# Front stage reordered on all engines, with the shift row's add on GpSimd

**Profiler page.** How to read it: one execution, slowest core, us unless ns; L and a number is a source line. 1 busy time by engine, 2 the same in 40 slices (tenths; PEclk the granted TensorE clock), 3 DMA queues, 4 the chain that set the end, 5 groups by cost and what they waited for, 6 DMA issues and landing times.

```text
span 2884.4 us, 50860 instructions
## 1 busy us (share of the span) xinstructions
PE 2615.4 (91%) x11757; PEld 2006.4 (70%) x11758; DVE 1684.7 (58%) x3501; ACT 1051.5 (36%) x2195; POOL 867.7 (30%) x1109
## 2 busy tenths in 40 slices
PE   6898888888897955999999999999999999999986
PEld 1166655665675624788888877888788888888775
DVE  1017866865785645656556766766556455565455
ACT  1012222222211114545445555555445444554222
POOL 0022114234323233333332333333333333333223
PEclk9999989898997767999999999999999999999998
DMA  7970111011011304988778998989778867887553
GB/s 251 339 284 26 41 52 45 36 37 66 1 44 38 118 22 152 295 237 249 210 195 265 299 267 272 290 268 280 204 227 236 245 169 197 242 248 213 165 197 119
DMA packets 255823, 515.18 MB, mean 179 GB/s; under 512 B 22349, under 2 KB 156453, under 8 KB 255746
## 3 DMA queue, kind: packets, MB, share of 16 engines
q1 hardware_dynamic: 203602, 334.70, 33.4%
q0 software_dynamic: 52160, 179.75, 25.1%
HBM read 391.53 MB, written 123.57 MB: 179 GB/s over the span
## 4 chain that ended last, share of the span: by engine, by line
PE 68%; DVE 8%; POOL 8%; issue 7%; DMA 5%; ACT 2%; SPq 1%; ACTq 0%; POOLq 0%; DVEq 0%
PE zb L1524 32%; PE mx L1524 16%; PE tp L1537 5%; DVE mx L956 5%; PE zb L1358 4%; POOL list_d L547 4%; PE mx L1380 4%; PE zb L1322 3%; DMA b_big<-in_w_ada 2%; PE zb L1473 1%; DMA b_win<-hf_d 1%; PE ly L1571 1%; POOL b_pa L520 1%; DMA b_big<-in_w_ada_final 1%; DMA b_xres<-in_x_prompt 1%
## 5 line engine op out<-in xcount | busy, mean ns | idle before, releaser
L1524 PE MATMUL zb<-b_wh,b_xh 128*128 (+1 forms) x1448 | 582.2, 402 | 22.5 <-DVE b_wl L1207 20.1
L1524 PE MATMUL zb<-b_wh,b_xl 128*128 (+1 forms) x1448 | 568.4, 393 | 0.0
L1524 PE MATMUL zb<-b_wl,b_xh 128*128 (+1 forms) x1448 | 567.2, 392 | 0.0
L627 POOL DMA_INDIRECT acc_d<-b_ob,b_sidx x164 | 279.0, 1701 | 854.2 <-DMA acc_d<-b_ob,b_sidx 494.6
L1207 DVE TENSOR_TENSOR b_wl<-b_win,b_wh (+1 forms) x780 | 481.3, 686 | 86.5 <-ACT b_wh L829 86.5
L829 ACT CAST b_wh<-b_win (+1 forms) x780 | 420.7, 623 | 79.7 <-issue 67.9
L956 DVE SCALAR_TENSOR_TENSOR mx<-b_a_buf,b_wdw,mx 128x256 f32<-128x256 f32 x928 | 364.2, 484 | 0.0
L1358 PE MATMUL zb<-b_hT,b_win 128*128 128x256 f32 x1536 | 343.3, 386 | 1.0 <-DVE b_mrow L916 0.8
L1358 PEld LDWEIGHTS zb<-b_hT,b_win 128*128 128x128 f32 x1536 | 297.1, 194 | 46.3 <-ACT b_mixP L686 1.7
L1524 PEld LDWEIGHTS zb<-b_wh,b_xh 128*128 128x128 f32 x1448 | 273.0, 189 | 77.1 <-issue 25.2
L1524 PEld LDWEIGHTS zb<-b_wh,b_xl 128*128 128x128 f32 x1448 | 273.0, 189 | 58.6
(11 more groups left out here) (232 smaller groups left out, 2959.3 us busy)
## 6 DMA issues: line engine op xcount, KB each, us to landing
b_win<-in_w_gate SPq DMA_DIRECT2D x64, 1024.0 KB, 6.1
b_win<-in_w_up SPq DMA_DIRECT2D x64, 1024.0 KB, 12.2
b_win<-in_w_down SPq DMA_DIRECT2D x64, 1024.0 KB, 14.1
b_big<-in_w_ada SPq DMA_DIRECT2D x12, 2048.0 KB, 8.9
acc_d<-b_x1b SPq DMA_DIRECT2D x1, 9216.0 KB, 35.8
b_xin<-in_x_prompt SPq DMA_DIRECT2D x16, 512.0 KB, 3.3
b_big<-in_w_ada_final SPq DMA_DIRECT2D x4, 2048.0 KB, 7.9
b_xres<-in_x_prompt SPq DMA_DIRECT2D x16, 512.0 KB
```

The lines of the kernel that those rows point to most:

```text
L627: G.indirect_dma_start(acc_d, bass.IndirectOffsetOnAxis(ap=sidx[i][:, 0:1], axis=0), ob[i][:], None, compute_op=ALU.add).then_inc(S["scatb ...
L1524: last = M.matmul(o, lhs, rhs, start=(first and n == 0), stop=(final and n == len(terms) - 1))
```

**Timings so far.**

| what | value |
|---|---|
| time, median of three | 2895.93 us |
| profiled execution, its own time | 2886.16 us |
| its span | 2884.4 us |
| busy TensorE / VectorE / ScalarE / GpSimd | 2615.4 / 1684.7 / 1051.5 / 867.7 us |
| mean granted TensorE clock | 0.945 |
| scatters of one step begin at | 578.57, 680.50, 782.84, 882.24 us |

**Task.**

```python
sh1, sc1, g1, sh2, sc2, g2 = jnp.split(jax.nn.silu(c) @ w_ada + b_ada, 6, axis=-1)
h = modulate(rms_norm(x, g_mix), sh1, sc1)          # h * (1 + scale) + shift
z = h @ w_in                                        # u (512), v (512), gt (512)
d, new_pool = multi_scale_pool(u, pool_prev, prev_valid)   # trailing means of 2/4/8/16, minus u
pool_out = einsum(d, w_pool) * pool_scale
a = v * jax.nn.sigmoid(gt)
yc, new_conv = causal_depthwise_conv(a, conv_prev, w_dw, b_dw)   # 31 taps
conv_out = jax.nn.silu(layer_norm(yc) * ln_g + ln_b)
x = x + g1 * (concatenate([pool_out, conv_out]) @ w_out)
h2 = modulate(rms_norm(x, g_ffn), sh2, sc2)
idx, wts = route(h2, w_router, b_router)            # 8 of 64 experts
x = x + g2 * (routed_experts(h2, idx, wts, ...) + shared_expert(h2))
```

**Patch.** TensorE: the product with `w_out` is split into its pool half (`w_out_pool`) and its convolution half (`w_out_conv`), each by halves of 512 columns; the pool half of the first tile is issued around the transposes of the convolution's result, that of the second tile ahead of `h_T(i)`, and the logits of the first tile stand between the halves of the second tile's product. VectorE: the convolution runs two channel groups through all 31 taps and then the other two; the second tile's residual moves to the start of the next step, and its mean and scaling into the convolution, before taps 4 and 6; taking the new input into `a_buf` and scaling the input two steps ahead move behind the first tile's residual. GpSimd: the second tile's power comes first in the next step, ahead of the scatters; the first tile's comes last; behind each of these powers GpSimd adds `B2b` to `h2`, which VectorE did. ScalarE: squares and drains are ordered to match. `mix_filled` and `mix_drained` count halves. Core of the diff:

```diff
@@ -547,10 +547,20 @@
                     G.indirect_dma_start(list_d, bass.IndirectOffsetOnAxis(ap=rows[0:nt, j, k:k + 1], axis=0),
                                          tokid[0:nt, j:j + 1], None).then_inc(S["scat"][j], 16)
 
-        def step(s, has_in, has_next, has_post, has_scatter, first=False):
-            if has_next:
-                for j in range(TPS):
-                    power(st[:, 2 + j:3 + j], st[:, 4 + j:5 + j], S["xms"], xt.step(), S["xrs"])
+        def x_power():
+            for j in range(TPS):
+                power(st[:, 2 + j:3 + j], st[:, 4 + j:5 + j], S["xms"], xt.step(), S["xrs"])
+
+        def x1_power(i, nt=P):
+            power(st[:, 9:10], st[:, 10:11], S["x1_ms"], i + 1, S["x1_rs"], nt)
+            pool.wait_ge(S["h2_scaled"], i + 1)
+            G.tensor_tensor(h2[0:nt, :], h2[0:nt, :], B2b[0:nt, :], ALU.add).then_inc(S["h2_ready"], 1)
+
+        def step(s, has_in, has_next2, has_post, has_prev, has_scatter, first=False):
+            if has_prev:
+                x1_power(lt_i.now - 1)
+            if has_scatter:
+                scatter(s - 3)
             if has_in:
                 for j in range(CH):
                     amul(s, j, has_post)
@@ -562,27 +572,32 @@
             if has_in:
                 diff(s, CH - 1, first, has_post)
             z.step((CH if has_post else 0) + (ZC if has_in else 0) + (TPS if has_post else 0))
-            if has_scatter:
-                scatter(s - 3)
+            if has_next2:
+                x_power()
             if has_post:
-                for j in range(TPS):
-                    power(st[:, 9:10], st[:, 10:11], S["x1_ms"], lt_i.step(), S["x1_rs"])
-
-        for j in range(TPS):
-            power(st[:, 2 + j:3 + j], st[:, 4 + j:5 + j], S["xms"], xt.step(), S["xrs"])
+                x1_power(lt_i.now)
+                lt_i.step(TPS)
+
+        x_power()
         pool.wait_ge(S["const_in"], 128)
         pool.wait_ge(S["init_st"], 32)
-        step(0, True, True, False, False, first=True)
-        step(1, True, True, True, False)
-        step(2, True, True, True, False)
-        with rolled(pool, NSUP - 4, {z: CH + ZC + TPS, xt: TPS, lt_i: TPS}) as i:
-            step(i + 3, True, True, True, True)
-        step(NSUP - 1, True, False, True, True)
+        x_power()
+        step(0, True, True, False, False, False, first=True)
+        pool.wait_ge(S["bc_in"], 64)
+        step(1, True, True, True, False, False)
+        step(2, True, True, True, True, False)
+        with rolled(pool, NSUP - 5, {z: CH + ZC + TPS, xt: TPS, lt_i: TPS}) as i:
+            step(i + 3, True, True, True, True, True)
+        step(NSUP - 2, True, False, True, True, True)
+        step(NSUP - 1, True, False, True, True, True)
+        x1_power(lt_i.now - 1)
         power(st[:, 2:3], st[:, 4:5], S["xms"], xt.step(), S["xrs"], NS)
-        step(NSUP, False, False, True, True)
...
@@ -728,13 +743,12 @@
                 wait(act, S["w_ready"], routed)
             A.activation(sg_r[0:nt, j, :], ms[0:nt, 0:NE], ACT.Sigmoid).then_inc(S["lg_drained"], 1)
 
-        def step(s, has_in, has_next, has_post, has_late, first=False):
+        def step(s, has_in, has_next, has_next2, has_post, has_prev, has_late, first=False):
             i = ti.now
-            if has_next:
-                for j in range(TPS):
-                    x_square(j, s + 2)
             if has_post:
                 pool_drain()
+            if has_prev:
+                x1_square(i - 1)
             if has_in:
                 win_drain(s, first, 0)
             if has_late:
@@ -746,12 +760,15 @@
                 for j in range(TPS):
                     xt_drain(j)
             if has_post:
+                ln_drain(0)
+            if has_next2:
                 for j in range(TPS):
-                    ln_drain(j)
-                x1_square(0)
+                    x_square(j, s + 3)
+            if has_post:
+                ln_drain(1)
+                x1_square(i)
                 h_drain(i)
                 gate_sigmoid(i, 0, s - 1)
-                x1_square(1)
                 ti.step(TPS)
...
@@ -934,28 +957,35 @@
             dve.wait_ge(S["xrs"], n)
             V.tensor_scalar(xin[j][0:nt, :], xin[j][0:nt, :], st[0:nt, 4 + j:5 + j], None, ALU.mult).then_inc(S["xn_ready"], 1)
 
-        def conv(p, first):
+        def take(p, first):
 
             dve.wait_ge(S["a_ready"], CH * p + CH)
             if not first:
                 chain(V.tensor_copy(a_buf[:, :, 0:CONVB], a_buf[:, :, SUP:SUP + CONVB]))
             V.tensor_copy(a_buf[:, :, CONVB:CONVB + SUP], av[:]).then_inc(S["a_taken"], 1)
+
+        def conv(p, first, prev):
+
             dve.wait_ge(S["a_taken"], p + 1)
             if not first:
                 dve.wait_ge(S["ly_filled"], ti.now)
-            if not first:
-                dve.wait_ge(S["mix_drained"], ti.now)
-            for k in range(TAPS):
-                for c in range(CH):
-                    win_, sum_ = a_buf[:, c, k:k + SUP], mx[c // 2][:, (c % 2) * SUP:(c % 2 + 1) * SUP]
-                    if k == 0:
-                        ins = V.tensor_scalar(sum_, win_, wdw[:, c, 0:1], vecT[:, c:c + 1], ALU.mult, ALU.add)
-                    else:
-                        dve.wait_ge(S["conv_link"], cv.now - CH + 1)
-                        o = y[:, c, :] if k == TAPS - 1 else sum_
-                        ins = V.scalar_tensor_tensor(o, win_, wdw[:, c, k:k + 1], sum_, ALU.mult, ALU.add)
-                    ins.then_inc(S["conv_link"], 1)
-                    cv.step()
+                dve.wait_ge(S["mix_drained"], 2 * ti.now)
+            for n in range(2):
+                for k in range(TAPS):
+                    if prev is not None and n == 0 and k == 4:
+                        mixer_ms(prev)
+                    if prev is not None and n == 0 and k == 6:
+                        mixer_in(prev, False)
+                    for c in (2 * n, 2 * n + 1):
+                        win_, sum_ = a_buf[:, c, k:k + SUP], mx[n][:, (c % 2) * SUP:(c % 2 + 1) * SUP]
+                        if k == 0:
+                            ins = V.tensor_scalar(sum_, win_, wdw[:, c, 0:1], vecT[:, c:c + 1], ALU.mult, ALU.add)
...
@@ -967,26 +997,28 @@
             V.tensor_scalar(yn[0:nt, :], ly[0:nt, :], bn2[0:nt, 0:1], st[0:nt, 7:8], ALU.subtract, ALU.mult).then_inc(S["ly_drained"], 1)
 
         def residual(i, first, nt=P):
-            dve.wait_ge(S["mix_filled"], i + 1)
-            dve.wait_ge(S["xres_in"], 16 * i + 16)
             if not first:
                 dve.wait_ge(S["x1_st"], 16 * i)
             for n in range(2):
-                last = V.tensor_tensor(x1b[0:nt, n * 512:(n + 1) * 512], mx[n][0:nt, :], g1b[0:nt, n * 512:(n + 1) * 512], ALU.mult)
-            last.then_inc(S["mix_drained"], 1)
-            dve.wait_ge(S["mix_drained"], i + 1)
+                dve.wait_ge(S["mix_filled"], 2 * i + n + 1)
+                V.tensor_tensor(x1b[0:nt, n * 512:(n + 1) * 512], mx[n][0:nt, :], g1b[0:nt, n * 512:(n + 1) * 512],
+                                ALU.mult).then_inc(S["mix_drained"], 1)
+            dve.wait_ge(S["mix_drained"], 2 * i + 2)
+            dve.wait_ge(S["xres_in"], 16 * i + 16)
             V.tensor_tensor(x1b[0:nt, :], x1b[0:nt, :], xres[0:nt, :], ALU.add).then_inc(S["x1_ready"], 1)
 
-        def mixer_in(i, first, nt=P):
+        def mixer_ms(i, nt=P):
 
             dve.wait_ge(S["x1_sq"], i + 1)
             V.tensor_scalar(st[0:nt, 9:10], st[0:nt, 8:9], 1.0 / D, EPS, ALU.mult, ALU.add).then_inc(S["x1_ms"], 1)
+
+        def mixer_in(i, first, nt=P):
+
             dve.wait_ge(S["x1_rs"], i + 1)
             if not first:
                 dve.wait_ge(S["h2_st"], 16 * i)
                 dve.wait_ge(S["h_filled"], 2 * i)
-            chain(V.scalar_tensor_tensor(h2[0:nt, :], x1b[0:nt, :], st[0:nt, 10:11], A2b[0:nt, :], ALU.mult, ALU.mult))
-            V.tensor_tensor(h2[0:nt, :], h2[0:nt, :], B2b[0:nt, :], ALU.add).then_inc(S["h2_ready"], 1)
+            V.scalar_tensor_tensor(h2[0:nt, :], x1b[0:nt, :], st[0:nt, 10:11], A2b[0:nt, :], ALU.mult, ALU.mult).then_inc(S["h2_scaled"], 1)
 
         def route(lg, group, tiles=TPS, nt=P):
 
...
@@ -1051,28 +1083,37 @@
             for q in S["scat"]:
                 wait(dve, q, 16 * TOPK * group)
 
-        def step(s, has_next, has_post, has_late, kind=""):
-            if has_next:
+        def step(s, has_in, has_next2, has_prev, has_late, kind=""):
+            i, second = ti.now, kind == "second"
+            if has_prev:
+                residual(i - 1, False)
+            conv(s - 1, second, i - 1 if has_prev else None)
+            if second:
+                bcast(h2)
+                dve.wait_ge(S["zero_st"], 48)
+            for j in range(TPS):
+                norm(i + j)
+            if has_late:
+                route(i, s - 2)
+            residual(i, second)
+            if has_next2:
                 for j in range(TPS):
                     xn_ms(j)
```

(178 more changed lines are left out.)

**Forecast.** The prediction took a loop of hand-overs as the bound, with TensorE's 87 us a turn as floor once shortened. Seven turns give 105 us and the tail 8: 2896 - 113 is 2783 us, range 2750 to 2825.

**After the run.** Change in run time: -4.0%.

The changed kernel takes 2781.14 us (median of four, 2775.71 to 2782.06), beside 2895.84 us for the kernel before (median of four, 2889.28 to 2897.26); the ratio is 0.9604, with a 95% interval of 0.9585 to 0.9623. That is 115 us less, inside the predicted range and 2 us from the predicted time.

What follows compares the result with a forecast made beforehand.

Steps and rivals of the forecast that it cites:

- neither VectorE nor TensorE fills a turn: Front stage, repeating every 102 us: TensorE busy 87 us and VectorE 73 us, so the turn is a loop of hand-overs.
- about 6.5 of the 8.45 us that VectorE waited for the first tile's product would go: After the convolution: doing the pool half before the normalised rows arrive removes about 6.5 us of VectorE's 8.45 us wait.
- moving the scatters would cut the 18.9 us between the two residuals to about 15: Between the residuals: scatters go behind the next tile's power and the add to GpSimd, so 18.9 us become about 15.
- of the 12.6 us from the second residual to the convolution's accumulations 8.6 us would go: Before the convolution: second tile's power and scaling run inside it, next input's work ahead; about 4 of 12.6 us stay.
- TensorE's 87 us of busy time a turn do not shrink and become the floor: Each front-stage turn: TensorE's 87 us stay and bound the turn, so 15 us are counted instead of 19.
- the sum of 19 us a turn: Front-stage turn: the three shrinking pieces of the loop together save 19 us, before TensorE's floor is applied.
- The seven turns that were counted at 15 us each: Front stage: seven turns between eight convolutions, at 15 us each, give 105 us.
- The way from the last convolution to the load of the assignments: The tail, whose power also gets out from behind scatters: an estimated 8 us more gained.
- the add on GpSimd would take 2.7 us for a tile: Shift row's add, ahead of the transposes: 2.7 us for 128x1024, estimated from 0.73 us for 128x256 on GpSimd.
- the convolution might stall when each accumulation depends on the one two before it: Convolution: an extra 0.2 us for each of 124 accumulations, 25 us a turn, would give about 2960 us; slower 0.04.

**Why the prediction was right, and which of its steps were not.**

The main cause is the order of the work around the convolution, on VectorE and TensorE together, with the scatters out of its way. A turn of the front stage, from one convolution's start to the next, fell from 101.9 to 86.0 us, and all seven turns together from 709.4 to 607.6 us: 101.8 of the 110.5 us between the two profiled executions. With VectorE's old order put back in the changed kernel it took 67 us more; with the pool half of the first tile's mixer product (the part that needs only old data) put back behind the convolution, 40 us more; with GpSimd's scatters put back ahead of the power, 107 us more. These sum to more than the gain, so the parts need each other. ScalarE's order changed too and was not put back by itself.

That neither VectorE nor TensorE fills a turn, and that the turn is a loop of hand-overs: right for the kernel before. TensorE idled 14.7 us a turn before; it idles 3.7 us after and then nearly fills the turn.

That about 6.5 of the 8.45 us that VectorE waited for the first tile's product would go: right in kind, somewhat low. The whole wait went, and the way from the convolution's end to the first residual fell from 23.3 to 15.1 us. With the pool half put back alone a turn took 6.3 us more. Part of the 8.2 us is the clock: before, the first eight matmuls of the product took 5.84 us behind the idle time, and the next eight of the same shape 3.60 us.

That moving the scatters would cut the 18.9 us between the two residuals to about 15: wrong. They are 18.9 us after as well, counted to the second residual's last half (to the end of its multiplication, 20.2 us before and 19.6 after). The step counted VectorE's wait for GpSimd (7.64 us, now 0.66) as time on the path, but TensorE has nearly that much to do between the residuals: it was busy for 17.7 of the 18.9 us before and is for 17.5 after, and now its product for the second tile ends last. In the kernel before, the product ended 3.1 us ahead of the second residual, and that was about all there was to gain. With the scatters moved alone in the old order, VectorE waited 5.0 us for that product instead, and the kernel gained 10 us, not the 46 us that six such waits make. The old trace had shown it: the first two turns, before any scatter was issued, took 99.9 and 101.3 us, the later ones 100.0 to 102.4 us.

That of the 12.6 us from the second residual to the convolution's accumulations 8.6 us would go: about right. The stretch up to the convolution's start fell by 8.8 us and the convolution grew by 1.2 us. With VectorE's order put back the stretch returned to 11.4 us and the turn to 95.6 us; some 2 us of that are a wait behind GpSimd's add, which the old order did not have.

That TensorE's 87 us of busy time a turn do not shrink and become the floor: wrong in the size. The turn ended below that floor, at 86.0 us, since the same matmuls took 82.3 us. Before, the granted clock averaged 0.78 behind the convolution and 0.68 ahead of it, between the full level of 2.4 GHz and the lower one of 1.2 GHz, in the stretches where TensorE had idled; after, it is 1.00 in the whole turn. So the 87 us held a price of the idle time. In the runs with one order put back the clock fell again, to 0.94 with the pool half, 0.96 with VectorE's order and 0.90 with the scatters over a turn, each time with a longer wait of TensorE. TensorE's busy time fell by 4.9 us a turn, beside the 15.9 us by which the turn got shorter; how much of the gain is the clock by itself was not isolated.

So the sum of 19 us a turn was about 3 us too high, mostly by the term between the residuals, and the floor took off 4 us: the 15 us that were left are near the 15.9 us measured by two errors that cancel, which is luck. The seven turns that were counted at 15 us each gave 101.8 us, not 105, as the last of them gained only 8.1. The way from the last convolution to the load of the assignments, estimated to gain 8 us, gained 9.7 us.

That the add on GpSimd would take 2.7 us for a tile: right, 2.34 to 2.79 us. It earns nothing: with the add back on VectorE the kernel took 2776.73 us, the same within the intervals, as TensorE then waits 1.3 us for a longer convolution instead of 1.2 us for the add.

That the convolution might stall when each accumulation depends on the one two before it: it did not. Of the accumulations in one group 48 take 18.89 us, 0.39 us each, and before 116 took 45.52 us, also 0.39 us each.

**What to carry to other kernels.**

Before a wait is priced, ask which other engine would be waited for once it is gone: here 7.64 us a step turned into 5.0 us of another wait, and moving the scatters alone brought 10 us. Nor is that price fixed: with the rest of the order changed, the same scatters in their old place cost 107 us. In a loop of hand-overs, cut a turn at the hand-overs and count each stretch by the engine that ends last in it; work that needs only old data (the pool half of a product, the next input's scaling, the second tile's norm) belongs into the stretch where that engine would stand. Don't take the busy time of TensorE as a floor while its granted clock is below one: here, with the idle time filled and the clock at 1.00 instead of 0.93, the same matmuls took 4.9 us less of a turn.

**What the runs showed of the hardware.**

An add on GpSimd holds up some of VectorE's operations and not others. While the add of 128x1024 ran (538.59 to 541.37 us), two scalings of the next input took 3.50 us together; with the add on VectorE the same two took 1.41 us. In the run with VectorE's order put back, the two small adds into the running counts, which there stand beside GpSimd's add, took 2.74 us, where they take 0.56 us otherwise. The convolution's accumulations beside an add kept their pace: the group of 48 that the add overlaps takes 18.89 us with the add on GpSimd and 18.89 us with it on VectorE. So the 1.23 us that the move takes off VectorE at the first tile are lost again in the next operation (2.09 us more); that costs nothing here, as VectorE then waits for TensorE.

The Trainium skill, "SBUF — State Buffer", section "Who interferes with whom", says that VectorE and GpSimd share a pair of ports that one instruction holds for its whole length, and that an instruction of VectorE contends when it has two inputs in SBUF beside a GpSimd instruction that reads SBUF, or when it runs in a two-port mode, not when it has at most one SBUF input outside those modes. Two of the three cases above agree as they stand: the counts' add has two SBUF inputs and stalled, and an accumulation takes one input from SBUF and one from PSUM and did not. The scalings, with one SBUF input, did stall, which fits a two-port mode; that they ran in one, no run here shows by itself.
